# A fused MLA and gated-linear-attention block on eight cores: weights stored by partition rows, the normalisation front moved from GpSimd to VectorE, the sines moved back in order

## What was changed

- The weight blocks are put in memory beforehand by partition rows: each of the 128 rows of a block is consecutive, and one load reads it as 128 rows of up to 16 KB. The matrix w_out and the three blocks of c_q are split in the same way, which changes how they are indexed.
- The order of the front is new: "xs" (the square sum) runs three tiles ahead, "xn" (the normalised tile) is a step of its own two tiles ahead, and the sines come after the first two square sums. The transposes of the sines, the rotary key group ("sm") and X1, X2 come later in it. The loads of w_ckv, w_small, w_uq and w_ukv are issued at other steps.
- The inverse root of each tile is two small GpSimd operations (mult-add, pow) in place of Ln and Exp on ScalarE.
- The latents stay in PSUM (banks 3 to 7) until VectorE multiplies them by the inverse norm straight into cqT and ckvT; the copies before it are gone. The sums of squares use banks 0 and 1.
- GpSimd's tensor work in the front is gone: VectorE scales w_uq and w_ukv (five operations, ahead of the first latents) and rotates the query parts. In the front ScalarE does VectorE's q and v copies.

```diff
@@ -103,27 +107,28 @@
 
 
     def quarters(c):
-        q0 = group(("lat", c, 0)) + group(("lat", c, 1)) + [("ones", c, 0)]
+        q0 = group(("lat", c, 0))
         if c > 0:
             q0 += group(("k", 0, c - 1)) + group(("v", 0, c - 1))
-        q0 += group(("lat", c, 2))
-        q1 = [("ones", c, 1)] + group(("sm", c)) + [("ones", c, 2)] + group(("lat", c, 3))
-        q2 = group(("lat", c, 4)) + [("ones", c, 3)]
+        q0 += group(("lat", c, 1)) + [("ones", c, 0)]
+        q1 = group(("lat", c, 2)) + [("ones", c, 1)] + group(("lat", c, 3))
+        q2 = [("ones", c, 2)] + group(("lat", c, 4)) + [("ones", c, 3)] + group(("sm", c))
         q3 = [("ones", c, 4)]
         if c < 3:
-            q2 += group(("X1", c)) + group(("X2", c))
-            q3 += group(("q", 0, c))
+            q3 += group(("X1", c)) + group(("X2", c)) + group(("q", 0, c))
         return [q0, q1, q2, q3]
 
-    out = [("rtr", 0, 0), ("rtr", 0, 1), ("xs", 0), ("xs", 1)]
+    out = [("xs", 0), ("xs", 1), ("xn", 0), ("xn", 1), ("sin",), ("xs", 2)]
     for t in range(NT):
+        if t + 3 < NT:
+            out.append(("xs", t + 3))
         if t + 2 < NT:
-            out.append(("xs", t + 2))
+            out.append(("xn", t + 2))
         out.append(("xt", t))
         if t >= 4:
             out += quarters(t // 4 - 1)[t % 4]
-        elif t < 3:
-            out += [("rtr", t + 1, 0), ("rtr", t + 1, 1)]
+        else:
+            out += [("rtr", t, 0), ("rtr", t, 1)]
         out.append(("xc", t))
     for part in quarters(3):
         out += part
...
-        elif st[0] == "ones" and st[2] in (2, 4):
-            B.take(st, 7)
+        elif st[0] == "ones" and st[2] in (0, 3):
+            B.take(("norm",) + (st[1], (2, 4)[st[2] // 3]), n_misc % 2)
+            n_misc += 1
         elif st[0] == "F" and st[2] == 0:
-            if st[1][0] in ("lat", "sm"):
-                B.take(st[1], 4 + n_lat % 3)
-                n_lat += 1
+            if st[1][0] == "lat":
+                B.take(st[1], 3 + st[1][2])
...
-    def load(name, slot, dram, c0, ncols, kcn, after):
+    def load(name, slot, after, kcn=8):
         n_loads[slot] += 1
-        W[name] = (slot, n_loads[slot], r3(slots[slot][:, 0:kcn * ncols], kcn), k3(dram)[:, :, c0:c0 + ncols], after)
...
+        i = BLOCKS.index(name)
+        W[name] = (slot, n_loads[slot], r3(slots[slot], kcn), slots[slot], wblk_d[i * 128:(i + 1) * 128, :], after)
...
-    load("vg1", 1, win_d, C_VG + 512, 512, 8, ("lat", 3, 4))
+    load("vg1", 1, ("sm", 3))
...
+    wcq = [r3(slots[0][:, 1024 * j:1024 * (j + 1)], 8) for j in range(3)]
...
-            engine.dma_start(out=wcq[:, :, j * 128:(j + 1) * 128], in_=k3(win_d)[:, :, C_CQ + j * 128:C_CQ + (j + 1) * 128]).then_inc(d_cq[j], 16)
-        engine.dma_start(out=wsm, in_=k3(wsm_d)).then_inc(d_sm, 16)
...
-        engine.dma_start(out=wckv, in_=k3(win_d)[:, :, C_CKV:C_CKV + 256]).then_inc(d_ckv, 16)
         engine.memset(V[0][:, :, 64:128], 1.0).then_inc(g_vones, 1)
 
-        def rotate(c):
-            sl = slice(c * 512, (c + 1) * 512)
-            e.wait_ge(*drained(("X1", c)))
-            e.wait_ge(*drained(("X2", c)))
-            TT(out=QR[0][:, sl], in0=ropet[0], in1=ropet[1], op=ALU.subtract).then_inc(g_qr, 1)
-            TT(out=QR[1][:, sl], in0=ropet[2], in1=ropet[3], op=ALU.add).then_inc(g_qr, 1)
-
         for st in FRONT:
-            if st == ("xt", 4):
-                e.wait_ge(v_xn, 4)
-                engine.dma_start(out=wuq, in_=k3(wuq_d)).then_inc(d_wuq, 16)
-                engine.dma_start(out=wukv, in_=k3(wukv_d)).then_inc(d_wukv, 16)
-            elif st == ("ones", 0, 1):
-
-                e.wait_ge(d_small, 32)
-                e.wait_ge(d_wuq, 16)
-                TT(out=wuq, in0=wuq, in1=gq_t.unsqueeze(2).to_broadcast([128, 3, 768]), op=ALU.mult).then_inc(g_w, 1)
-                e.wait_ge(d_wukv, 16)
-                TT(out=wukv, in0=wukv, in1=gkv_t.unsqueeze(2).to_broadcast([128, 2, 1024]), op=ALU.mult).then_inc(g_w, 1)
-            elif st == ("xt", 12):
-                e.wait_ge(v_xn, 12)
+            if st == ("xt", 0):
+                engine.dma_start(out=slots[1][:, 0:2048], in_=wckv_d).then_inc(d_ckv, 16)
+                engine.dma_start(out=slots[1][:, 2048:3072], in_=wsm_d).then_inc(d_sm, 16)
+            elif st == ("xt", 2):
+                engine.dma_start(out=wuq, in_=r3(wuq_d, 3)).then_inc(d_wuq, 16)
+                engine.dma_start(out=wukv, in_=r3(wukv_d, 2)).then_inc(d_wukv, 16)
+            elif st == ("xt", 11):
                 load_slot("qg")
                 load_slot("kg")
-            elif st[0] == "ones" and st[2] == 2:
-                _, c, _ = st
-                e.wait_ge(a_lrs, 2 * c + 1)
-                for j in range(3):
-                    e.wait_ge(*drained(("lat", c, j)))
-                    sl = cqT[:, j, c * 512:(c + 1) * 512]
-                    TT(out=sl, in0=sl, in1=rtmp[1], op=ALU.mult).then_inc(g_lq, 1)
-            elif st[0] == "F" and st[1][0] == "X2" and st[2] == 2:
-                rotate(st[1][1])
+            elif st[0] == "xs":
+
+                t = st[1]
+                ss, ms, rs = (st0[:, 3 * t + k:3 * t + k + 1] for k in range(3))
+                e.wait_ge(a_xss, t + 1)
+                engine.tensor_scalar(out=ms, in0=ss, scalar1=1.0 / D, scalar2=EPS, op0=ALU.mult, op1=ALU.add).then_inc(g_xms, 1)
+                e.wait_ge(g_xms, t + 1)
+                TT(out=rs, in0=ms, in1=mhalf[:, 0:1], op=ALU.pow).then_inc(g_xrs, 1)
 
         e.wait_ge(v_kr, 4)
-        e.wait_ge(*full(("ones", 3, 4)))
-        e.wait_ge(v_lkv, 8)
-        e.wait_ge(g_lq, 12)
+        e.wait_ge(*full(("norm", 3, 4)))
+        for j in range(5):
+            e.wait_ge(*drained(("lat", 3, j)))
         engine.memset(V[1][:, :, 64:128], 1.0).then_inc(g_vones, 1)
...
-                e.wait_ge(g_w, 2)
-                e.wait_ge(v_lkv, 2 * c + 2)
+                e.wait_ge(v_w, 5)
+                for j in range(3, 5):
+                    evacuated(("lat", c, j))
...
-                    evacuated(("xt", NT - 1))
-                    for cc, j in ((3, 2), (3, 3), (3, 4)):
-                        evacuated(("lat", cc, j))
-                    evacuated(("sm", 3))
+                    for j in range(3):
+                        evacuated(("lat", 3, j))
...
-        e.wait_ge(v_ang, 11)
-        for idx in range(2):
-            src = r3(ang[1][:, idx * 256:(idx + 1) * 256], NT).unsqueeze(2).to_broadcast([128, NT, 8, 16])
-            engine.activation(out=rep[idx].rearrange("p (t h f) -> p t h f", t=NT, h=8), in_=src, func=AF.Sin).then_inc(a_sin, 1)
         e.wait_ge(v_const, 4)
         e.wait_ge(g_const, 23)
         n_sq = 0
         for st in FRONT:
             if st[0] == "xs":
                 t = st[1]
-                ss, ln, rs = (st0[:, 3 * t + k:3 * t + k + 1] for k in range(3))
                 e.wait_ge(d_xs[t % NXB], 16 * (t // NXB + 1))
-                engine.activation(out=junk, in_=xs[t % NXB], func=AF.Square, accum_out=ss).then_inc(a_xss, 1)
-                e.wait_ge(a_xss, t + 1)
-                engine.activation(out=ln, in_=ss, func=AF.Ln, scale=1.0 / D, bias=eps_t).then_inc(a_xln, 1)
-                e.wait_ge(a_xln, t + 1)
-                engine.activation(out=rs, in_=ln, func=AF.Exp, scale=-0.5).then_inc(a_xrs, 1)
+                e.wait_ge(a_xss, t)
+                engine.activation(out=junk, in_=xs[t % NXB], func=AF.Square, accum_out=st0[:, 3 * t:3 * t + 1]).then_inc(a_xss, 1)
+            elif st[0] == "sin":
+
+                e.wait_ge(v_ang, 11)
+                for idx in range(2):
+                    src = r3(ang[1][:, idx * 256:(idx + 1) * 256], NT).unsqueeze(2).to_broadcast([128, NT, 8, 16])
+                    engine.activation(out=rep[idx].rearrange("p (t h f) -> p t h f", t=NT, h=8), in_=src, func=AF.Sin).then_inc(a_sin, 1)
...
                 n_sq += 1
-                if j >= 3:
-                    engine.activation(out=ckvT[:, j - 3, c * 512:(c + 1) * 512], in_=bank(b), func=AF.Copy).then_inc(B.drained[b], 1)
...
-                    e.wait_ge(*((g_lq, 3 * c) if j == 2 else (v_lkv, 2 * c)))
+                    for jj in range(3) if j == 2 else range(3, 5):
+                        evacuated(("lat", c - 1, jj))
                 engine.activation(out=rtmp[i + 1], in_=rtmp[i], func=AF.Exp, scale=-0.5).then_inc(a_lrs, 1)
+            elif st[0] == "F" and st[1][0] == "q" and st[2] == 2:
+                _, p, c = st[1]
+                sl = slice(c * 512, (c + 1) * 512)
+                b = filled(st[1])
+                for h in range(2):
+                    op = engine.activation(out=Qall[0:64, h, sl], in_=bank(b)[64 * h:64 * h + 64, :], func=AF.Copy)
+                op.then_inc(B.drained[b], 1)
+            elif st[0] == "F" and st[1][0] == "v" and st[2] == 3:
+                _, p, c = st[1]
+                e.wait_ge(g_vones, 1)
+                b = filled(st[1])
```

(128 more changed lines are left out.)

28 lines of the change are left out of this document (12 added, 16 removed).

## The program it belongs to

```python
h = rmsnorm(x, g_in)
proj = h @ w_in                      # 1024 x 6320, split into 11 parts
c_q, c_kv, k_r, z_mla, q_g, k_g, v_g, a_lr, z_gla, gate_mla, gate_gla = split(proj)
q  = rmsnorm(c_q, g_q) @ w_uq        # latent 384 -> 8 heads x 96, the last 32 get rope
kv = rmsnorm(c_kv, g_kv) @ w_ukv     # latent 256 -> 8 heads x (64 + 64)
k  = concat(k_nope, rope(k_r))       # one rotary key shared by the 8 heads
o_mla = causal_softmax_attention(q, k, v)
y_mla = (o_mla * silu(z_mla)) @ w_proj_mla
o_gla = gated_linear_attention(q_g, k_g, v_g, log_sigmoid(a_lr @ w_gla_gate + b) / 16)
y_gla = (rmsnorm(o_gla, g_gla) * silu(z_gla)) @ w_proj_gla
x = x + (sigmoid(gate_mla) * y_mla + sigmoid(gate_gla) * y_gla) @ w_out
return rmsnorm(x, g_final)
```

## The kernel as it stood

| | before |
|---|---|
| time, median of 3 runs | 836.08 us (835.92 to 836.44) |
| profiled execution, its own time | 838.29 us |
| its span (slowest core, core 0) | 836.7 us |
| spans of the 8 cores | 829.6 to 836.7 us |
| PE / VectorE / ScalarE / GpSimd busy | 740.1 / 406.7 / 448.1 / 111.6 us |
| granted TensorE clock, by core | 0.977 to 0.982 |
| DMA packets, and bytes moved | 31391, 48.10 MB |
| of them on the software queue (weights) | 22000, 19.47 MB |

### Profiler output for the unedited kernel

The page is one execution under the profiler, slowest core; times in us unless marked ns, Lnnn a source line. Parts: engine busy times, 40 slices in busy tenths (PEclk is TensorE's granted clock), DMA queues, the critical chain, the costliest instruction groups (busy, mean ns, idle before and its releaser), DMA issues.

```text
span 836.7 us, 12488 instructions; the slowest of 8 cores (829.6 to 836.7 us)
## 1 busy us (share of the span) xinstructions
PE 740.1 (88%) x3888; PEld 357.1 (43%) x3888; DVE 406.7 (49%) x646; ACT 448.1 (54%) x814; POOL 111.6 (13%) x146
## 2 busy tenths in 40 slices
PE   1487886798989999999998888789999999999996
PEld 0334433344444444443335554444444444444442
DVE  5478765435434322156655666652222243333666
ACT  4567546678877888856666566542222211111443
POOL 3063332000000000000001222220600050000000
PEclk9789899999999999999999999999999999999998
DMA  9932707000000000060041000039641200000486
GB/s 170 203 108 86 108 13 125 1 1 14 1 14 1 1 2 1 1 101 0 1 65 38 1 1 2 1 55 211 107 77 31 41 10 1 1 1 1 157 292 256
DMA packets 31391, 48.10 MB, mean 57 GB/s; under 512 B 6608, under 2 KB 23888, under 8 KB 31328
## 3 DMA queue, kind: packets, MB, share of 16 engines
q0 software_dynamic: 22000, 19.47, 16.3%
q1 hardware_dynamic: 9328, 27.84, 10.9%
HBM read 56.80 MB, written 8.39 MB: 78 GB/s over the span
## 4 chain that ended last, share of the span: by engine, by line
PE 70%; DVE 9%; ACT 8%; issue 8%; DMA 3%; POOL 1%; DVEq 1%; ACTq 0%; POOLq 0%
PE psum L922 13%; PE psum L805 7%; PE psum L932 7%; PE psum L917 7%; PE psum L835 7%; PE psum L742 6%; PE psum L823 5%; PE psum L851 3%; PE psum L911 3%; PE psum L709 3%; DMA arena<-w_ukv 2%; PE psum L842 2%; DVE arena L1317 2%; ACT arena L1006 2%; PE psum L882 1%
## 5 line engine op out<-in xcount | busy, mean ns | idle before, releaser
L1006 ACT ACTIVATE arena<-psum 128x1024 bf16<-128x1024 f32 (+1 forms) x160 | 146.8, 934 | 47.6 <-PE psum L805 30.7
L1096 ACT ACTIVATE arena<-psum 128x512 f32<-128x512 f32 x64 | 38.2, 597 | 156.7 <-PE psum L922 156.7
L922 PE MATMUL psum<-arena 128*128 128x512 bf16 x512 | 121.0, 379 | 0.0
L805 PE MATMUL psum<-arena 96*128 96x512 bf16 (+1 forms) x320 | 90.3, 351 | 7.4 <-ACT arena L1006 6.7
L851 PE MATMUL psum<-arena 128*128 128x512 bf16 x384 | 90.1, 383 | 1.3 <-ACT arena L1062 1.3
L823 PE MATMUL psum<-arena 128*128 128x512 bf16 (+1 forms) x320 | 85.9, 350 | 0.0
L742 PE MATMUL psum<-arena 128*128 128x512 bf16 x256 | 74.9, 382 | 2.6 <-DVE arena L1176 2.5
L922 PEld LDWEIGHTS psum<-arena 128*128 128x128 bf16 x512 | 50.1, 98 | 60.4
L1246 DVE TENSOR_TENSOR arena<-psum,arena 64x512 bf16<-64x512 f32 x32 | 22.0, 689 | 88.6 <-ACT arena L1022 88.5
L917 PE MATMUL psum<-arena 128*128 128x512 bf16 x256 | 60.5, 379 | 0.0
L835 PE MATMUL psum<-arena 128*128 128x512 bf16 x256 | 58.2, 380 | 0.0
(11 more groups left out here) (146 smaller groups left out, 1139.6 us busy)
## 6 DMA issues: line engine op xcount, KB each, us to landing
arena<-x SPq DMA_DIRECT2D x32, 512.0 KB, 6.4
arena<-w_in POOLq DMA_DIRECT2D x11, 1024.0 KB, 11.3
out<-arena SPq DMA_DIRECT2D x16, 512.0 KB, 4.2
arena<-w_proj_gla POOLq DMA_DIRECT2D x2, 1024.0 KB, 15.8
arena<-w_out POOLq DMA_DIRECT2D x2, 1024.0 KB, 10.6
arena<-w_proj_mla POOLq DMA_DIRECT2D x1, 1024.0 KB, 12.7
arena<-w_in POOLq DMA_DIRECT2D x3, 256.0 KB, 16.8
arena<-arena SPq DMA_DIRECT2D x12, 64.0 KB, 2.4
```

Source lines behind the costliest of these rows:

```text
L805: mm = engine.matmul(bank(b + m)[:, n0:512], lhsT=Kall[0:96, i, kt * 128:(kt + 1) * 128], rhs=Qall[0:96, i, c * 512 + n0:(c + 1) * 512], s ...
L922: mm = engine.matmul(bank(b), lhsT=wg[:, kc, cols], rhs=hT[:, kc, sl], start=(kc == 0), stop=(kc == 7))
L1006: engine.activation(out=PT[u % NPT][:, :, n0:512], in_=bank2(b)[:, :, n0:512], func=AF.Exp, scale=SCALE).then_inc(B.drained[b], 1)
L1096: engine.activation(out=yt[n % 2], in_=bank(b), func=AF.Tanh, scale=0.5).then_inc(B.drained[b], 1)
```

## Forecast, written ahead of the run

Until attention starts, near 125 us, PE was taken as not yet full, with 14.9 us idle from 40 to 125 us, and nearly full behind that. Sum: 836 - 7 - 9 = 820 us, range 809 to 829 us.

## On the chip

Slower: a run takes 3.5% more time than it did.

The changed kernel took 865.32 us (median of 4 runs, 863.78 to 866.45) against 836.0 us before: a ratio of 1.0353, 95% interval 1.0329 to 1.0376. It is slower by 29 us.

The account below looks back on a forecast made before the run.

Parts of the forecast that it names:

- The first step: At the start: with squares ahead of the sines, x tile 4 and the first latent matmul come about 7 us sooner.
- the wider rows: Weight loads in the front: wider rows of the weights should shorten those of w_uq and w_ukv a little; no size given.
- The second step: From 40 to 125 us: 9 of PE's 14.9 us idle go, as VectorE scales latents from PSUM without GpSimd tensor work.
- The way to a slower kernel that I had named: In the front: VectorE, waiting in order for w_ukv, holds back next tiles and PSUM; about 840 us, chance of slower 0.03.
- Behind the front: Behind 125 us: PE nearly full in work left alone, so the front's gain should reach the end almost whole.

## Afterwards

### Why the prediction was wrong

**The main cause.** The prediction was 820 us, 16 us faster than before; the change took 865.32 us, 29 us slower, because its order and its use of PSUM tie PE, ScalarE and VectorE into a ring once per chunk of 512 tokens and, more weakly, once per tile. The five latents of a chunk hold five of the eight banks until they are scaled, the x transposes have one bank instead of two, and q has to wait for the bank of X1, which VectorE frees only after it has scaled the key-value latents. ScalarE copies the tile out only behind q, and the next transposes need the bank of that copy. Putting q ahead of X1 and X2, and nothing else, brought 24 of the 29 us back (865.32 to 840.97 us). Moving ScalarE's copy of a tile ahead of the latents of its quarter brought 17 us back (848.08 us). Each opens the same ring: the stage of the latents got shorter by 20.7 us and by 16.9 us, and by 21.2 us with both. And the kernel before, given one bank for the transposes and no other part of the change, lost 13 us (849.77 against 836 to 838 us).

**The first step: the latents start 7 us sooner. Right in size, but in part by luck.** The first latent matmul started at 29.9 us instead of 36.6, in the mean of the cores (39.8 on the slowest core before, which is the figure I had started from). I had put that down to the sines, which no longer stand ahead of the first squares. But with the weights' new layout alone, sines first as before, it started at 31.6 us: 5.0 of the 6.7 us. I had given the wider rows no share in this and only thought that they would shorten the loads of w_uq and w_ukv a little. What the order of the sines brings without the layout was not run. The start was also not kept: in the changed kernel ScalarE, in order, waited 6.5 us for x tile 7 with the first latent's square behind it, and PE stood 4.2 us for that square (core 2).

**The second step: 9 us of PE's idle time between 40 and 125 us would go. This is the step that failed.** I expected it because VectorE would scale each group of latents straight out of PSUM, with no GpSimd work between a latent and its use. It grew instead, from 14.9 to 29.4 us (on the slowest core of each profile; 85 less 20.34, 19.55 and 15.74), and the stage from the first latent to the first score from 81.5 to 107.1 us. The price of each operation was right: VectorE's scaling from PSUM takes 685 ns, against the 0.7 us I used, its whole busy time fell from 406.7 to 401.3 us, and the waits for w_ukv and for GpSimd's scalings are gone. What I left out, as if it cost nothing, was what the diff does to who waits for whom: that the transposes of a tile ("xt") take one bank instead of two, that q and X1 now use one bank in the same quarter, and that ScalarE, which now copies q out, has its copy of the tile ("xc") behind that in its order. This follows from the two programs and could be read before any run.

**The granted clock made it dearer.** In the stage of the latents on one core PE was busy for 72.05 us at a granted clock of 0.86 in the changed kernel, and 64.19 us at 0.98 with q put first, for the same matmuls. So 7.9 of the 22.4 us that this stage regained came back as clock and 14.5 us as idle time. I had priced waits by their own length only.

**The way to a slower kernel that I had named had the right engine and the wrong wait.** I had VectorE waiting for w_ukv ahead of the latents, for 840 us in all. VectorE is in the ring and does hold back PSUM, but it did not wait for w_ukv, and it is not overloaded: it was busy for about 50 us of the stage whether that took 107.8 us or, with q put first, 85.4 us, and for 62.1 us in the kernel before, which was faster. With GpSimd's work in the front gone, its normalised tile took 1.28 us on average instead of 1.51 us (core 6).

**Behind the front I expected no change, and 8 us came from there.** The stage from the first score to the first gate grew by 5.8 us. The rotary keys are now made a quarter later, and their copies within SBUF leave just ahead of 1 MB weight loads; ScalarE stood 4.1 us for one on core 2. With that group a quarter earlier the stage was 235.0 us again (it had been 235.7 before and 241.5 after), though the latents' stage lost 3 us by it and the kernel gained only 3 us. Another 1.2 us in the cores' mean, 3.9 us on the slowest, came ahead of the merge, where GpSimd's scaling of a block of w_proj_gla now meets VectorE's last product (4.28 us for one that took 0.42 us); in the run that also put this scaling behind the product no core lost it. The new layout without the rest of the change shows the loss too, on two cores. The last 1 us, at the two stages behind, has no run.

**What stays open.** With q first, the early copy of the tile and GpSimd's scaling later, all three, the kernel takes 837.43 us, the same as before, though its latents start 6.7 us sooner: its stage of the latents is still 85.9 us against 81.5, and the one behind it 240.3 against 235.7. For the first, PE waits up to 6.4 us (core 0) for a square behind an x tile that has not landed; the rest was not taken apart. The second is not explained. The keys are late there too, but ScalarE waits at most 0.2 us for a copy, and moving the keys was tried only in the changed kernel. What differs on core 0 in the first 100 us of attention is the granted clock, 0.89, 0.89 and 0.96 in its three stretches against 0.99, 0.96 and 1.00 before. No run gave GpSimd its work back, so what moving it to VectorE is worth by itself was not measured.

### What to carry to other kernels

When a change gives PSUM banks to one use, list for every other use how many banks it has left and which engine's instruction frees each one; then follow the in-order programs round from that instruction. Two groups that share a bank want the one that is drained quickly, by an engine with nothing ahead of it, first: that order alone was worth 24 us here. If PE, VectorE and ScalarE all lose busy share at once, look for such a ring, not for the engine with the longest operations. And price a wait of PE by more than its length: here 7.9 of the 22.4 us that came back were clock.

### What the runs showed of the hardware

- One VectorE product of two bf16 operands in SBUF took 0.42 us alone and 4.28 us beside GpSimd's tensor_scalar on 128x2048 bf16, the latter on three of the eight cores.
- VectorE's 72 operations of the latents' stage took 62.14 us in the kernel before, with GpSimd busy for 35.54 us of it, and 50.66 us after the change, with GpSimd busy for 12.17 us (core 6). They are not all the same operations; the one that is, the normalised tile, took 1.51 us on average and then 1.28 us.
- The same matmuls (about 350 of the latents' stage) took 72.05 us of PE at a granted clock of 0.86 and 64.19 us at 0.98; more idle time between them and the lower clock came together, in this case within one stage.
- Weights read in rows of up to 16 KB instead of 512 bytes to 4 KB, and nothing else changed, brought the packets of the program from 31391 to 12703 and the first latent 5.0 us forward, while the time of the kernel stayed within the noise (0.9967 of before, 0.9933 to 1.0001).
